# Attention with the sinks as a 193rd score column, probabilities scaled by VectorE and GpSimd, and three packed transposes a unit

## The chip, the cores and the metric

The kernel runs on the 8 cores of one Trainium2 chip. Each core computes 128 of the 1,024 tokens; no data passes between cores. The metric is the device time of the slowest core in microseconds (us), lower is better.

## The reference

The reference is a decoder of two layers, a retention layer and a sliding-window attention layer, each followed by a gated MLP with a short convolution (`conv_ffn`). Only the attention changes:

```python
def swa_sink_attention(h, w_q, w_o, sinks, k_band, v_band, bias, mask):
    q = (h @ w_q).reshape(B, NB, BLOCK, SWA_KV_HEADS, SWA_GROUP, SWA_HEAD_DIM)
    s = jnp.einsum('bnqhgd,bnkhd->bnhgqk', q, k_band) * (SWA_HEAD_DIM ** -0.5)
    s = jnp.where(mask[None, :, None, None], s + bias[None, None], -jnp.inf)
    m = jnp.maximum(jnp.max(s, axis=-1, keepdims=True), sink)
    e = jnp.exp(s - m)
    p = e / (jnp.sum(e, axis=-1, keepdims=True) + jnp.exp(sink - m))
    o = jnp.einsum('bnhgqk,bnkhd->bnqhgd', p, v_band)
    return o.reshape(B, S, SWA_HEADS * SWA_HEAD_DIM) @ w_o
```

There are 16 query heads of 64 dimensions on 4 key/value heads; a query sees the last 128 keys. A sink is one more score of each head, which takes part in the maximum and in the sum but has no value vector.

## The kernel before, in words

Every engine has a hand-written program in its own order; semaphores join them. Weights arrive as tiles of 512 KB over SyncE's queue (L486). In the second layer the projections for the queries (L921), the attention's output (`out_product`, L993) and the MLP's up-projection (L848) take the landed tile itself in float32; the MLP's down-projection takes tiles that ScalarE (L1082) and VectorE (L1434) split in two, and TensorE waits for these.

A core holds 130 queries: 128 of its own and 2 ahead of them (the halo, which the later convolution needs). Attention is cut into 9 units. Eight have 64 queries of four heads, as two columns of tiles: partitions are 2 heads by 64 queries, and beside each other lie two more heads with 192 keys each, so a unit's scores are 128x384. Unit 5 (`HALO_AT`) is the halo: 2 queries by 16 heads, 32 partitions by 130 keys.

The units go through the engines in these orders:
- TensorE: in step s, `scores(s + 4)`, `probs_turned(s)`, `weighted(s - 1)`. The first four `scores` stand between the query projections. `probs_turned` (L959) multiplies the unnormalised exponentials, used as the stationary operand, with a diagonal of the reciprocal sums, so it turns and scales in one; it has two products of 128 keys and two of 64 keys. `weighted` (L986) multiplies with the values. Before unit 0 stand three fillers `keep_clock` (L753). In step 7, 8 output products follow, after step 8 four more, then `weighted(8)` and the rest.
- VectorE: `soft_in(0..2)`, then in step s `soft_out(s)` and `soft_in(s + 3)`. `soft_in` adds the bias (L1893), takes the maximum (L1899), joins the sink to it (L1900) and gets the sink's distance from it (L1901). `soft_out` adds the sink's exponential to the sum (L1907), takes the reciprocal (L1908) and writes the diagonal (L1911).
- ScalarE: in step s, `exponentials(s + 2)` (L1342, one for each of the two head columns, and L1344 for the sinks), `probs_out(s)` (L1353, two copies of the turned probabilities out of PSUM), `attended_out(s - 1)` (L1357).
- GpSimd: nothing but four small copies for the halo's queries (`q_halo`, L2027), which `scores(5)` waits for; in the MLPs it multiplies (L2009) and subtracts (L2011).

Values are turned to token-major order by 10 transposes (L933, L934, L937) right after the first query projection; three copies of ScalarE (L1368 to L1371) take them out, and unit 0's scores wait for that. `bias_masked` (L1851 to L1855) prepares the bias tables on VectorE in the middle of the first layer's down-projection. A float32 product stands as two records in the trace, a transpose as one.

## Time and profile before

| | us |
|---|---|
| median of 3 runs | 888.75 (888.49 to 889.22) |
| the profiled execution | 887.88 |
| its span on the slowest core (core 0) | 886.0 |
| spans of all cores | 879.0 to 886.0 |
| TensorE matmul busy, core 0 | 831.0 (94%) |
| VectorE busy | 632.4 (71%) |
| ScalarE busy | 380.8 (43%) |
| GpSimd busy | 117.3 (13%) |

A matmul's busy time contains its latency, and overlaps the next one's: what a stream of them costs is read from start to start. The granted clock stands as a share of 2.4 GHz, so 0.50 is 1.2 GHz. The attention stage of core 0 runs from about 718 to 744 us.

### The profile page before, as it was taken

The page shows a single profiled execution, that of the slowest core. Times are in us where ns is not written, and L with a number is a line of the kernel's source. Part 1 is how long each engine was busy: PE and PEld are TensorE (multiplying, and loading weights), DVE is VectorE, ACT ScalarE, POOL GpSimd, SP SyncE. Part 2 cuts the span into 40 slices and gives each one's busy share as a digit, 9 for nine tenths or more (in the row PEclk, how much of TensorE's full clock was granted, in tenths as well). Part 3 has the DMA queues.
Part 4 walks back from the last instruction along what each step waited for, and adds up shares of the span by engine and source line. Part 5 has one row for each costly group of instructions (what it writes and reads, how often), then busy time and mean ns, then how long its engine had stood idle before and what let it go on. Part 6 is the DMA issues. An engine that isn't in the chain of part 4 may idle for free.

```text
span 886.0 us, 15573 instructions; the slowest of 8 cores (879.0 to 886.0 us)
## 1 busy us (share of the span) xinstructions
PE 831.0 (94%) x6223; PEld 770.8 (87%) x6223; DVE 632.4 (71%) x1057; ACT 380.8 (43%) x701; POOL 117.3 (13%) x127
## 2 busy tenths in 40 slices
PE   4389999999999999999988999999999999999997
PEld 2277998888899999899986999999997878899975
DVE  2885875877957775797876999999876362543377
ACT  2355560313332223334355666665543463333365
POOL 0000000000000000000003555553002100122210
PEclk9699999999999999999998999999998998999999
DMA  8998773345257676977781788887963333488895
GB/s 241 345 307 249 233 218 105 130 141 169 72 193 229 220 240 186 302 258 217 209 295 32 247 272 268 274 272 237 337 235 95 120 120 106 164 265 292 291 308 191
DMA packets 58165, 192.45 MB, mean 217 GB/s; under 512 B 6172, under 2 KB 12653, under 8 KB 57838
## 3 DMA queue, kind: packets, MB, share of 16 engines
q1 hardware_dynamic: 49712, 177.67, 62.0%
q10 hardware_dynamic: 8382, 13.80, 5.4%
q8 instruction: 49, 0.80, 0.4%
q14 instruction: 22, 0.18, 0.1%
HBM read 187.72 MB, written 3.72 MB: 216 GB/s over the span
## 4 chain that ended last, share of the span: by engine, by line
PE 59%; DVE 18%; DMA 9%; issue 7%; ACT 4%; POOL 1%; SPq 1%; ACTq 0%; DVEq 0%; POOLq 0%
PE ps L503 13%; PE ps L504 13%; PE ps L505 13%; PE ps L848 9%; DMA raw<-in_stream 7%; DVE w_split L1434 3%; ACT w_split L1082 2%; DVE raw L1417 2%; PE ps L993 2%; DMA raw_first<-in_stream 2%; PE ps L921 2%; DVE raw_first L1417 1%; PE ps L567 1%; POOL small L1962 1%; PE ps L765 1%
## 5 line engine op out<-in xcount | busy, mean ns | idle before, releaser
L1434 DVE TENSOR_TENSOR w_split<-raw,w_split 128x1024 fp32r<-128x1024 f32 x164 | 208.6, 1277 | 55.0 <-ACT w_split L1082 53.9
L1082 ACT ACTIVATE w_split<-raw 128x1024 fp32r<-128x1024 f32 x164 | 172.5, 1056 | 148.0 <-DMA raw<-in_stream 103.6
L503 PE MATMUL ps<-tokens,w_split 128*128 128x260 f32 (+1 forms) x448 | 146.0, 326 | 13.5 <-DVE tokens L1492 11.5
L505 PE MATMUL ps<-tokens,w_split 128*128 128x260 f32 (+1 forms) x448 | 143.0, 319 | 0.0
L504 PE MATMUL ps<-tokens,w_split 128*128 128x260 f32 (+1 forms) x448 | 142.5, 318 | 0.0
L1417 DVE SCALAR_TENSOR_TENSOR raw<-raw,c_row 128x1024 f32<-128x1024 f32 x96 | 117.0, 1224 | 21.8 <-DMA raw<-in_stream 21.7
L503 PE MATMUL ps<-h_layer,w_split 128*128 128x260 f32 x384 | 110.3, 287 | 4.9 <-POOL h_layer L1998 4.9
L504 PE MATMUL ps<-h_layer,w_split 128*128 128x260 f32 x384 | 108.5, 282 | 0.0
L505 PE MATMUL ps<-h_layer,w_split 128*128 128x260 f32 x384 | 108.5, 282 | 0.0
L503 PEld LDWEIGHTS ps<-tokens,w_split 128*128 128x128 f32 x448 | 86.5, 193 | 22.7 <-issue 11.1
L504 PEld LDWEIGHTS ps<-tokens,w_split 128*128 128x128 f32 x448 | 86.7, 194 | 6.0
L1962 POOL TENSOR_TENSOR small<-small 65x4 f32<-65x4 f32 (+3 forms) x13 | 12.9, 996 | 593.9 <-DVE small L1456 326.2
L505 PEld LDWEIGHTS ps<-tokens,w_split 128*128 128x128 f32 x448 | 86.3, 193 | 5.3
L848 PEld LDWEIGHTS ps<-h_own,raw 128*128 128x128 f32 x704 | 79.2, 190 | 0.6 <-issue 0.5
L848 PE MATMUL ps<-h_own,raw 128*128 128x130 f32 x704 | 79.3, 274 | 0.0
L503 PEld LDWEIGHTS ps<-h_layer,w_split 128*128 128x128 f32 x384 | 72.3, 188 | 7.3 <-POOL h_layer L1998 6.4
L504 PEld LDWEIGHTS ps<-h_layer,w_split 128*128 128x128 f32 x384 | 72.2, 188 | 0.1
L503 PE MATMUL ps<-scores,w_split 128*128 128x260 f32 (+1 forms) x256 | 72.3, 283 | 0.0
L505 PEld LDWEIGHTS ps<-h_layer,w_split 128*128 128x128 f32 x384 | 72.2, 188 | 0.0
L504 PE MATMUL ps<-scores,w_split 128*128 128x260 f32 (+1 forms) x256 | 72.2, 282 | 0.0
L505 PE MATMUL ps<-scores,w_split 128*128 128x260 f32 (+1 forms) x256 | 72.1, 281 | 0.0
L1842 DVE SCALAR_TENSOR_TENSOR conv<-ps,cols,conv 128x259 f32<-128x259 f32 (+1 forms) x88 | 36.5, 415 | 46.6 <-ACT conv L1292 46.6
(242 smaller groups left out, 1678.4 us busy)
## 6 DMA issues: line engine op xcount, KB each, us to landing
raw<-in_stream SPq DMA_DIRECT2D x312, 512.0 KB, 5.4
raw_first<-in_stream SPq DMA_DIRECT2D x16, 512.0 KB, 16.6
raw<-in_xt SPq DMA_DIRECT2D x8, 512.0 KB, 5.0
x_keys<-in_x ACTq DMA_DIRECT2D x2, 1528.0 KB, 17.8
gs_dram<-spare ACTq DMA_DIRECT2D x16, 130.0 KB, 4.7
silu_g<-gs_dram ACTq DMA_DIRECT2D x1, 2080.0 KB, 10.5
x_keys<-in_x SPq DMA_DIRECT2D x1, 1040.0 KB, 12.5
qtab<-in_qtab ACTq DMA_DIRECT2D x1, 1040.0 KB, 9.7
```

Of the source, the lines that this page charges most:

```text
L503: pe.matmul(o, wh, xh, start=first, stop=False)
L504: pe.matmul(o, wh, xl, start=False, stop=False)
L505: return pe.matmul(o, wl, xh, start=False, stop=last)
L567: last = pe.matmul(bank(4 + part)[:, 0:NH // 2], mean_d, key_sq[:, k, c:c + NH // 2], start=(half == 0 and k == 0), stop=(half == 1 and k ...
L848: return pe.matmul(bank(i % 4)[:, 0:OWN], w[:, k, :], h_own[:, k, :], start=(k == 0), stop=(k == KT - 1))
L921: last = pe.matmul(bank(i % 4)[:, 0:OWN], w[:, k, :], h3[:, k, :], start=(k == 0), stop=(k == KT - 1))
L993: return pe.matmul(bank(WO_BANK[d])[:, 0:OWN], w_whole(N_WO + d)[:, k, :], o1[:, k, :], start=(k == 0), stop=(k == KT - 1))
L1082: act.activation(split(m)[:, 0, :], landed(act, PLACE[m]), ACT.Copy).then_inc(w_hi, 1)
L1417: v.scalar_tensor_tensor(r, r, 1.0, c_row, ALU.mult, ALU.mult, accum_out=mods[:, u:u + 1]).then_inc(unit_used, 1)
L1434: v.tensor_tensor(split(m)[:, 1, :], landed(v, PLACE[m]), split(m)[:, 0, :].bitcast(F32), ALU.subtract).then_inc(raw_used, 1)
L1842: link(v.scalar_tensor_tensor(dst[:, 1:], src[:, :n_tok - 1], w[1], dst[:, 1:], ALU.mult, ALU.add))
L1962: gp.tensor_tensor(dst[0:wide, 0:parts], src[0:wide, 0:parts], power[0:wide, 0:parts], ALU.pow).then_inc(rs_ready, 1)
```

## The change

The sink's score is copied as a 193rd column into the bias tables (once, in `bias_masked`), and the matching PSUM column is set to zero, so that the addition, the maximum and the exponential with its sum take the sink along; four small operations a unit go. VectorE now scales the first head column's exponentials (128x192) into `probs` and GpSimd the second's, both after the reciprocal. TensorE turns the 384 packed columns of `probs` with three 128x128 transposes in place of four products; the middle one has 64 keys of either head column, so the values are turned into a layout to match: 20 operations on halves of the partitions in place of 10, five copies in place of three, two of them on VectorE. ScalarE takes the turned probabilities out with one copy of 384 columns in place of two of 256. In steps 1 to 8 `hold_clock` issues one-pass fillers (128x512, fp32r) ahead of the wait for the probabilities: one each, three each in steps 5 and 6. The core of the diff (indentation cut; the halo's products, views and semaphore names left out):

```diff
@@ -929,40 +935,50 @@
         pe.wait_ge(kv_out, 4)
         for b in range(2):
             for t in range(2):
-                at = K_AT[b]
-                pe.transpose(bank(4)[:, 256 * b + P * t:256 * b + P * t + P], VTt[:, t, at:at + P], ident)
-                pe.transpose(bank(5)[0:KB - P, 256 * b + P * t:256 * b + P * t + P],
-                             VTt[:, t, at + P:at + KB], ident)
+                at, to = K_AT[b], HD * (2 * b + t)
+                low, high = slice(0, HD), slice(HD, P)
+                pe.transpose(bank(4)[:, to:to + HD], VTt[low, t, at:at + P], ident[low, low])
+                pe.transpose(bank(5)[:, to:to + HD], VTt[high, t, at + HD:at + KB], ident[high, high])
+                pe.transpose(bank(4)[low, 256 + to:256 + to + HD], VTt[low, t, at + P:at + KB], ident[low, low])
+                pe.matmul(bank(5)[high, 256 + to:256 + to + HD], VTt[high, t, at:at + HD], ident[high, high],
+                          start=True, stop=True)
         for t in range(2):
-            last = pe.transpose(bank(6)[0:HALO, P * t:P * t + P], VTt[:, t, HK_AT:K_AT[0]], ident)
+            pe.transpose(bank(6)[0:HALO, P * t:P * t + P], VTt[:, t, HK_AT:K_AT[0]], ident)
+            last = pe.transpose(bank(7)[:, HD * t:HD * t + HD], VTt[high, t, K_AT[0]:K_AT[0] + P], ident[high, high])
         last.then_inc(v_turned, 1)
+def hold_clock(n, b):
+    w = G2[:, 0, :]
+    for _ in range(n):
+        pe.matmul(bank(b), w[:, 0:P], w[:, 0:512], start=True, stop=True)
 def probs_turned(s):
     if s == 0:
         pe.wait_ge(q1_out, 6)
     elif s > 1:
-        pe.wait_ge(pt_out, 2 * s - 2)
+        pe.wait_ge(pt_out, turned_count(s - 2))
     if s == 0:
         keep_clock(3, 0)
+    else:
+        hold_clock(3 if s in (HALO_AT, HALO_AT + 1) else 1, s % 2)
     pe.wait_ge(sc_prob, s + 1)
+    own, to = probs[:, s % 2], bank(s % 2)
     if s == HALO_AT:
-        pe.matmul(turned_bank(s, 0)[0:P, 0:2 * QH], st_halo[0:2 * QH, HALO:HK], rden[0:2 * QH, s % 2, 0:2 * QH],
-                  start=True, stop=True)
-        pe.matmul(turned_bank(s, 1)[0:HALO, 0:2 * QH], st_halo[0:2 * QH, 0:HALO], rden[0:2 * QH, s % 2, 0:2 * QH],
-                  start=True, stop=True).then_inc(pt_done, 1)
+        heads = ident[0:2 * QH, 0:2 * QH]
+        pe.transpose(to[0:P, 0:2 * QH], own[0:2 * QH, HALO:HK], heads)
+        pe.transpose(to[0:HALO, 2 * QH:4 * QH], own[0:2 * QH, 0:HALO], heads).then_inc(pt_done, 1)
         return
-    for j in range(2):
-        wide = P if j == 0 else KB - P
-        for n in range(2):
-            at = KB * n + P * j
-            last = pe.matmul(turned_bank(s, j)[0:wide, P * n:P * n + P], st[:, s % 4, at:at + wide],
-                             rden[:, s % 2, P * n:P * n + P], start=True, stop=True)
+    for j in range(3):
+        if j == 1:
+            pe.wait_ge(sc_prob_pool, pool_count(s))
+        last = pe.transpose(to[:, P * j:P * j + P], own[:, P * j:P * j + P], ident)
     last.then_inc(pt_done, 1)
 def weighted(s):
-    pe.wait_ge(pt_out, 2 * s + 2)
+    pe.wait_ge(pt_out, turned_count(s))
     if s < 2:
         pe.wait_ge(q1_out, 7 + s)
     else:
@@ -971,22 +987,24 @@
...
     t, _, b = unit(s)
-    for j in range(2):
-        rows = P if j == 0 else KB - P
-        for n in range(2):
-            last = pe.matmul(bank(2 + s % 2)[HD * n:HD * n + HD, 0:P],
-                             vtok[0:rows, j, b, P * t + HD * n:P * t + HD * n + HD],
-                             pT[0:rows, s % 2, j, P * n:P * n + P], start=(j == 0), stop=(j == 1))
-    last.then_inc(pv_done, 1)
+    to = bank(2 + s % 2)
+    keys_of = pT[:, s % 2]
+    pe.matmul(to[0:HD, 0:P], vtok[:, 0, 0, b, t], keys_of[:, 0:P], start=True, stop=False)
+    pe.matmul(to[HD:P, 0:P], vtok[:, 1, 0, b, t], keys_of[:, 2 * P:3 * P], start=True, stop=False)
+    pe.matmul(to[0:HD, 0:P], vtok[0:HD, 0, 1, b, t], keys_of[0:HD, P:2 * P], start=False, stop=True)
+    pe.matmul(to[HD:P, 0:P], vtok[HD:P, 1, 1, b, t], keys_of[HD:P, P:2 * P], start=False,
+              stop=True).then_inc(pv_done, 1)
 def out_product(d, k):
@@ -1338,19 +1356,21 @@
     act.wait_ge(sc_max, s + 1)
     rows, heads = (2 * QH, 1) if s == HALO_AT else (P, 2)
     for n in range(heads):
-        e = st_halo[0:rows] if s == HALO_AT else st[:, s % 4, KB * n:KB * n + KB]
-        act.activation(e, e, ACT.Exp, bias=stat[0:rows, s % 4, 1, n:n + 1],
-                       accum_out=stat[0:rows, s % 4, 2, n:n + 1])
-    act.activation(stat[0:rows, s % 4, 3, 0:heads], stat[0:rows, s % 4, 3, 0:heads], ACT.Exp).then_inc(sc_exp, 1)
+        e = st_halo[0:rows] if s == HALO_AT else st[:, s % 4, (KB + 1) * n:(KB + 1) * n + KB + 1]
+        last = act.activation(e, e, ACT.Exp, bias=stat[0:rows, s % 4, 1, n:n + 1],
+                              accum_out=stat[0:rows, s % 4, 2, n:n + 1])
+    last.then_inc(sc_exp, 1)
 def probs_out(s):
     act.wait_ge(pt_done, s + 1)
     if s > 1:
         act.wait_ge(pv_done, s - 1)
-    wide = 2 * QH if s == HALO_AT else 2 * P
-    for j in range(2):
-        rows = slice(0, P if j == 0 else HALO if s == HALO_AT else KB - P)
-        act.activation(pT[rows, s % 2, j, 0:wide], turned_bank(s, j)[rows, 0:wide], ACT.Copy).then_inc(pt_out, 1)
+    own = bank(s % 2)
+    if s == HALO_AT:
+        act.activation(pT[:, s % 2, 0:2 * QH], own[:, 0:2 * QH], ACT.Copy).then_inc(pt_out, 1)
+        act.activation(pT[0:HALO, s % 2, 2 * QH:4 * QH], own[0:HALO, 2 * QH:4 * QH], ACT.Copy).then_inc(pt_out, 1)
+    else:
+        act.activation(pT[:, s % 2], own[:, 0:3 * P], ACT.Copy).then_inc(pt_out, 1)
 def attended_out(s):
     act.wait_ge(pv_done, s + 1)
@@ -1848,10 +1869,12 @@
     v.wait_ge(bias_in, 16 * 6)
     v.wait_ge(kmask_in, 16)
     v.wait_ge(sink_in, 16)
-    link(v.tensor_scalar(nsink, nsink, -1.0, None, ALU.mult))
+    link(v.tensor_copy(st_halo[0:2 * QH, HK:HK + 1], nsink[0:2 * QH, 8:9]))
+    for b in range(2):
+        link(v.tensor_copy(biasm[b][:, :, KB:KB + 1], nsink[:, 0:8].unsqueeze(2)))
     both = kmask[:, 0:2 * KB].rearrange("p (b c) -> p b c", b=2)
-    link(v.tensor_tensor(bias_late, bias, both[:, 1:2, :].to_broadcast([P, 8, KB]), ALU.add))
-    link(v.tensor_tensor(bias, bias, both[:, 0:1, :].to_broadcast([P, 8, KB]), ALU.add))
+    link(v.tensor_tensor(bias_late[:, :, 0:KB], bias[:, :, 0:KB], both[:, 1:2, :].to_broadcast([P, 8, KB]), ALU.add))
+    link(v.tensor_tensor(bias[:, :, 0:KB], bias[:, :, 0:KB], both[:, 0:1, :].to_broadcast([P, 8, KB]), ALU.add))
     link(v.tensor_tensor(bias_halo[0:2 * QH], bias_halo[0:2 * QH], kmask[0:2 * QH, 2 * KB:], ALU.add))
 for i in range(2 * FT + 1):
@@ -1878,39 +1901,39 @@
 for i in range(4):
     feed(N_KV + i + 2)
+v.wait_ge(v_tok, 4)
+for n in range(2):
+    rows = slice(HD * n, HD * n + HD)
+    link(v.tensor_copy(vtok[rows, n, 1].rearrange("p b t c -> p (b t c)"), bank(4 + n)[rows, 256:512]))
+v.memset(ps.rearrange("p (b c) -> p b c", b=8)[:, 4:8, KB:KB + 1], 0.0).then_inc(v_tok, 1)
+v.wait_ge(v_tok, 5)
 def soft_in(s):
     v.wait_ge(sc_done, s + 1)
     if s == HALO_AT:
         rows, heads = slice(0, 2 * QH), 1
-        e = st_halo[rows]
-        v.tensor_tensor(e, bank(score_at(s))[rows, 0:HK], bias_halo[rows], ALU.add).then_inc(sc_out, 1)
-        sinks, spread = nsink[rows, 8:9], e.unsqueeze(1)
+        v.tensor_tensor(st_halo[rows, 0:HK], bank(score_at(s))[rows, 0:HK], bias_halo[rows], ALU.add).then_inc(sc_out, 1)
+        e = st_halo[rows].unsqueeze(1)
     else:
         rows, heads = slice(0, P), 2
-        e = st[:, s % 4]
+        e = st[:, s % 4].rearrange("p (n c) -> p n c", n=2)
         if s >= 4:
-            v.wait_ge(pt_done, s - 3)
-        v.tensor_tensor(e.rearrange("p (n c) -> p n c", n=2),
-                        bank(score_at(s), 2).rearrange("p (n x) -> p n x", n=2)[:, :, 0:KB],
+            v.wait_ge(sc_prob_pool, pool_count(s - 4))
+        v.tensor_tensor(e, bank(score_at(s), 2).rearrange("p (n x) -> p n x", n=2)[:, :, 0:KB + 1],
                         unit_heads(biasm[unit(s)[2]], s), ALU.add).then_inc(sc_out, 1)
-        sinks, spread = unit_heads(nsink, s), e.rearrange("p (n c) -> p n c", n=2)
     v.wait_ge(sc_out, s + 1)
-    m, nm, ds = (stat[rows, s % 4, a, 0:heads] for a in (0, 1, 3))
-    link(v.tensor_reduce(m, spread, AX.X, ALU.max, negate=True))
-    link(v.tensor_tensor(nm, m, sinks, ALU.min))
-    v.tensor_tensor(ds, nm, sinks, ALU.subtract).then_inc(sc_max, 1)
+    v.tensor_reduce(stat[rows, s % 4, 1, 0:heads], e, AX.X, ALU.max, negate=True).then_inc(sc_max, 1)
 def soft_out(s):
     rows, heads = (2 * QH, 1) if s == HALO_AT else (P, 2)
     den = stat[0:rows, s % 4, 0, 0:heads]
     v.wait_ge(sc_exp, s + 1)
-    link(v.tensor_tensor(den, stat[0:rows, s % 4, 2, 0:heads], stat[0:rows, s % 4, 3, 0:heads], ALU.add))
-    link(v.reciprocal(den, den))
+    v.reciprocal(den, stat[0:rows, s % 4, 2, 0:heads]).then_inc(sc_den, 1)
+    v.wait_ge(sc_den, s + 1)
     if s > 1:
         v.wait_ge(pt_done, s - 1)
-    v.tensor_tensor(rden[0:rows, s % 2, 0:heads * rows].rearrange("p (n c) -> p n c", n=heads),
-                    ident[0:rows, 0:rows].unsqueeze(1).to_broadcast([rows, heads, rows]),
-                    den.unsqueeze(2).to_broadcast([rows, heads, rows]), ALU.mult).then_inc(sc_prob, 1)
+    e, wide = (st_halo[0:rows], HK) if s == HALO_AT else (st[:, s % 4], KB)
+    v.tensor_scalar(probs[0:rows, s % 2, 0:wide], e[:, 0:wide], den[:, 0:1], None, ALU.mult).then_inc(sc_prob, 1)
@@ -2018,6 +2041,16 @@
 gp.memset(q_halo, 0.0).then_inc(halo_zero, 1)
 gp.wait_ge(halo_zero, 1)
+def probs_scaled(s):
+    gp.wait_ge(sc_den, s + 1)
+    if s > 1:
+        gp.wait_ge(pt_done, s - 1)
+    gp.tensor_tensor(probs[:, s % 2, KB:2 * KB], st[:, s % 4, KB + 1:2 * KB + 1],
+                     stat[:, s % 4, 0, 1:2].to_broadcast([P, KB]), ALU.mult).then_inc(sc_prob_pool, 1)
+probs_scaled(0)
+gp.wait_ge(sc_prob_pool, 1)
 gp.wait_ge(q1_out, KT)
 for t in range(2):
     for n in range(2):
@@ -2025,6 +2058,10 @@
         for_heads = q_halo[rows, t].rearrange("p (i t r a n) -> p t n a r i", i=2, t=2, r=2, a=2)[:, t, n]
         own = qT[rows, GQ * t:GQ * t + GQ, 0:HALO].rearrange("p (a r) i -> p a r i", a=2)
         gp.tensor_copy(for_heads, own).then_inc(halo_set, 1)
+gp.wait_ge(halo_set, 4)
+for s in range(1, UNITS):
+    if s != HALO_AT:
+        probs_scaled(s)
 end_roots(OWN // QB)
 ffn(1, N_UP1, OWN)
```

## Rows read from the trace of the kernel before

**Rows 1.** Start of three instructions on core 0's TensorE, by timeline: start, duration, line
```profile
720.36 1.18 PE L959 MATMUL ps<-root_den,soft 128*128 128x128 f32 x7
721.28 0.32 PE L986 MATMUL ps<-probs_turned,v_tokens 128*64 128x128 f32 x1
...
722.50 1.18 PE L959 MATMUL ps<-root_den,soft 128*128 128x128 f32 x7
```

**Rows 2.** Groups, core 0, 719.9 to 728.5 us: busy us, mean ns | idle before, releaser
```profile
L1353 ACT ACTIVATE probs_turned<-ps 128x256 f32<-128x256 f32 x5 | 1.9, 384 | 3.2 <-PE ps L959 3.2
...
L1899 DVE TENSOR_REDUCE small<-soft 128x2 f32<-128x384 f32 x3 | 1.7, 553 | 0.1
L1911 DVE TENSOR_TENSOR root_den<-tab,small 128x256 f32<-128x256 f32 x3 | 1.3, 425 | 0.1
...
L1893 DVE TENSOR_TENSOR soft<-ps,bias 128x384 f32<-128x384 f32 x2 | 1.1, 554 | 0.8 <-PE ps L959 0.8
...
L1908 DVE RECIPROCAL small<-small 128x2 f32<-128x2 f32 x3 | 0.5, 166 | 0.1
```

**Rows 3.** Timeline of core 0's TensorE at the halo unit and behind it
```profile
728.57 0.40 PE L950 MATMUL ps<-root_den,soft_halo 32*128 32x32 f32 x2
...
730.80 1.15 PE L959 MATMUL ps<-root_den,soft 128*128 128x128 f32 x7 [0.95 <-DVE root_den L1911]
```

**Rows 4.** Windows of core 0: length, busy by engine, then granted clock, DMA share, GB/s
```profile
732.00:733.00 1.00, 1.00 (x17) 0.92 (x16) 0.50 (x2) 0.82 (x3) 0.00 (x0) 1.00 0.00 0
733.00:734.00 1.00, 1.00 (x8) 0.78 (x8) 0.00 (x0) 0.01 (x1) 0.00 (x0) 0.57 0.08 16
...
739.00:740.00 1.00, 1.00 (x6) 0.97 (x5) 0.00 (x0) 0.00 (x0) 0.00 (x0) 0.51 0.00 0
```

**Rows 5.** Matmuls of two lines, core 0: count, ns min/median/max, first and last start
```profile
L959 PE MATMUL ps<-root_den,soft x64: 272/275/476, 718.7 to 740.5; 128*128 128x128 f32 x32, 128*64 128x128 f32 x32
...
L993 PE MATMUL ps<-attn_out,raw x128: 272/275/586, 735.6 to 756.0; 128*128 128x130 f32 x128
```

**Rows 6.** The same two lines on core 2
```profile
L959 PE MATMUL ps<-root_den,soft x64: 272/275/377, 720.1 to 738.7; 128*128 128x128 f32 x32, 128*64 128x128 f32 x32
...
L993 PE MATMUL ps<-attn_out,raw x128: 272/275/378, 735.9 to 754.2; 128*128 128x130 f32 x128
```

**Rows 7.** Span and mean granted clock of core 2
```profile
core 2: 883.9 us, clock 0.974
```

**Rows 8.** Timeline of core 0's TensorE at the turned values and at unit 0's scores
```profile
700.07 0.27 PE L933 MATMUL ps<-tab,v_window 128*128 128x128 f32 x1
...
701.16 5.54 PE L921 MATMUL ps<-h_queries,raw 128*128 128x130 f32 x48
706.62 0.56 PE L898 MATMUL ps<-k_window,q_own 64*64 64x192 f32 x8
707.11 2.06 PE L921 MATMUL ps<-h_queries,raw 128*128 128x130 f32 x16
```

**Rows 9.** Two one-pass products of 512 columns that follow each other, core 0, timeline
```profile
851.68 0.40 PE L1060 MATMUL ps<-w_split,gated_ffn 128*128 128x512 f32 x1
851.91 0.39 PE L1061 MATMUL ps<-w_split,gated_ffn 128*128 128x512 f32 x1
```

**Rows 10.** GpSimd's product of 130 columns in the MLP, core 0, timeline
```profile
801.37 0.46 POOL L2009 TENSOR_TENSOR conv<-conv 128x130 f32<-128x130 f32 x1 [1.97 <-DVE conv L1843]
```

**Rows 11.** Around the bias tables, core 0: VectorE, then TensorE, timeline
```profile
650.17 0.17 DVE L1851 TENSOR_SCALAR nsink<-nsink 128x9 f32<-128x9 f32 x1
...
657.14 0.39 PE L503 MATMUL ps<-gated_ffn,w_split 128*128 128x260 f32 x1 [0.92 <-DVE w_split L1434]
```

**Rows 12.** What TensorE waited for on core 2, 718 to 745 us: total, times, longest
```profile
PE ps L959 <- DVE root_den L1911: 1.0, 1, 1.0
```

**Rows 13.** GpSimd's product later, and what VectorE ran then, core 0, timeline
```profile
844.82 1.44 POOL L2009 TENSOR_TENSOR conv<-conv 128x130 f32<-128x130 f32 x1 [2.46 <-DVE conv L1843]
...
844.72 1.23 DVE L1434 TENSOR_TENSOR w_split<-raw,w_split 128x1024 fp32r<-128x1024 f32 x1
```

More of the change, by code:

```diff
@@ L276, in trunk @@
         o_sq = view("ret_sq", s_at, 14776, 4 * W).rearrange("p (t c) -> p t c", t=4)
-        bias = view("bias", s_at, 11448, 8 * KB).rearrange("p (h c) -> p h c", h=8)
-        kmask = view("kmask", s_at, 11448 + 8 * KB, 2 * KB + HK)
-        bias_late = view("bias_late", s_at, 13504, 8 * KB).rearrange("p (h c) -> p h c", h=8)
-        bias_halo = view("bias_halo", s_at, 15040, HK)
+        bias = view("bias", s_at, 11448, 8 * (KB + 1)).rearrange("p (h c) -> p h c", h=8)
+        kmask = view("kmask", s_at, 11448 + 8 * (KB + 1), 2 * KB + HK)
+        bias_late = view("bias_late", s_at, 13512, 8 * (KB + 1)).rearrange("p (h c) -> p h c", h=8)
+        bias_halo = view("bias_halo", s_at, 15064, HK)
         biasm = [bias, bias_late]
@@ L285, in trunk @@
         qT = view("q_own", s_at, 7184, KT * OWN).rearrange("p (k c) -> p k c", k=KT)
[L286 to L288 removed]
+        vtok = view("v_tokens", s_at, 8224, 2 * 512).rearrange("p (n j b t c) -> p n j b t c", n=2, j=2, b=2, t=2)
+        pT = view("probs_turned", s_at, 9248, 2 * 3 * P).rearrange("p (q c) -> p q c", q=2)
+        probs = view("probs", s_at, 10016, 2 * 2 * KB).rearrange("p (q c) -> p q c", q=2)
         ms_row = view("ms_row", ktab_at, 0, W)
@@ L304, in trunk @@
         v_halo = view("v_halo", spare_at, 64, 256)
-        st_halo = view("soft_halo", spare_at, 320, HK)
+        st_halo = view("soft_halo", spare_at, 320, HK + 1)
+        v_first = view("v_tokens_halo", spare_at, 456, P).rearrange("p (t c) -> p t c", t=2)
         raw_places = [raw[:, r, :] for r in range(3)] + [
@@ L347, in attended, with turned_count, pool_count @@
             return o1[:, at:at + 2, HALO + AQ * b:HALO + AQ * b + AQ]
-        def turned_bank(s, j):
-            return bank(s % 2)[:, 2 * P * j:2 * P * j + 2 * P]
+        def turned_count(s):
+            return s + 1 + (1 if s >= HALO_AT else 0)
+        def pool_count(s):
+            return s + 1 - (1 if s >= HALO_AT else 0)
         def weighted_bank(s):
@@ L402, in trunk @@
         sc_done, sc_out, sc_max, sc_exp, sc_prob = (sem(n) for n in ("sc_done", "sc_out", "sc_max", "sc_exp", "sc_prob"))
+        sc_den, sc_prob_pool = sem("sc_den"), sem("sc_prob_pool")
         pt_done, pt_out, pv_done, pv_out = (sem(n) for n in ("pt_done", "pt_out", "pv_done", "pv_out"))
@@ L892, in scores @@
                 if s == 0:
-                    pe.wait_ge(v_tok, 3)
+                    pe.wait_ge(v_tok, 5)
                 own = HALO + AQ * b
@@ L973, in weighted @@
                             rows = P if j == 0 else HALO
-                            v_rows = vtok[:, 0, 0] if j == 0 else v_halo
-                            heads = pT[0:rows, s % 2, j, 0:2 * QH].rearrange("p (i t r a n) -> p t n a r i", i=2, t=2, r=2, a=2)
+                            at = 2 * QH * j
+                            heads = pT[0:rows, s % 2, at:at + 2 * QH].rearrange("p (i t r a n) -> p t n a r i", i=2, t=2, r=2, a=2)
                             for n in range(2):
-                                last = pe.matmul(bank(2 + s % 2)[HD * n:HD * n + HD, 8 * t:8 * t + 8],
-                                                 v_rows[0:rows, P * t + HD * n:P * t + HD * n + HD], heads[:, t, n],
+                                own = v_first[:, t] if n else vtok[:, 0, 0, 0, t]
+                                if j == 1:
+                                    own = v_halo[0:rows, P * t + HD * n:P * t + HD * n + HD]
+                                last = pe.matmul(bank(2 + s % 2)[HD * n:HD * n + HD, 8 * t:8 * t + 8], own, heads[:, t, n],
                                                  start=(j == 0), stop=(j == 1))
@@ L1243, in _ @@
                             act.wait_ge(w_done, N_V)
-                        act.dma_start(bias[AQ * h:AQ * h + AQ, 4 * t - 8:4 * t - 4, :], bias_rows(h, t - 2)).then_inc(bias_in, 16)
+                        act.dma_start(bias[AQ * h:AQ * h + AQ, 4 * t - 8:4 * t - 4, 0:KB], bias_rows(h, t - 2)).then_inc(bias_in, 16)
             def y_take(end, d):
@@ L1879, in _ @@
                 feed(N_KV + i + 2)
+            v.wait_ge(v_tok, 4)
+            for n in range(2):
+                rows = slice(HD * n, HD * n + HD)
+                link(v.tensor_copy(vtok[rows, n, 1].rearrange("p b t c -> p (b t c)"), bank(4 + n)[rows, 256:512]))
+            v.memset(ps.rearrange("p (b c) -> p b c", b=8)[:, 4:8, KB:KB + 1], 0.0).then_inc(v_tok, 1)
+            v.wait_ge(v_tok, 5)
             def soft_in(s):
```

11 lines of the change are left out of this document (4 added, 7 removed).

## The prediction

> **What bounds the kernel now.** I read the list of cores first, then the page's chain, then core 0's timeline over the attention stage, its groups by form, and windows of 1 us for the clock. Outside attention the chain of work runs on TensorE's products nearly everywhere, and the change touches them in two places only. Inside attention TensorE repeats a pattern: from one unit's L959 to the next is 722.50 - 720.36 = 2.14 us, in which the L959 products take 721.28 - 720.36 = 0.92 us and `weighted` with the next `scores` the other 1.22 us [rows 1]. It is not alone. VectorE's work for a unit is L1893 0.55, L1899 0.55, L1911 0.43, and four small ones at L1908's 0.17 (L1900, L1901, L1907 and L1908 itself) [rows 2], in all 2.2 us. Two engines are thus full with the same period, so relieving one alone would give nothing. ScalarE is not full: it stood idle for 3.2 us in five units before its copies [rows 2]. At the halo unit TensorE runs short of work and waits 0.95 us for VectorE's diagonal [rows 3].
>
> Soon after that wait the clock falls: it is still 1.00 at 732 to 733 us, 0.57 in the next microsecond and 0.51 at 739 to 740 [rows 4], so for about 7 us the array runs at 1.2 GHz. From the first L959 to the last L993 core 0 takes 756.0 - 718.7 = 37.3 us [rows 5]; core 2, where the clock does not fall there, takes 754.2 - 720.1 = 34.1 us [rows 6]. The fall costs 3.2 us. Without it core 0's span would be 886.0 - 3.2 = 882.8, and core 2, with 883.9, would be the slower of the two [rows 7]. That is a ceiling: a cure for the clock alone gives 886.0 - 883.9 = 2.1 us.
>
> **The change, part by part.**
>
> **TensorE in the units.** Removed: eight times 0.92 us = 7.4 us [rows 1], and 0.4 us of the halo's products [rows 3]. Added: a transpose is one record instead of two, and ten of them took 701.16 - 700.07 = 1.09 us, 0.11 each [rows 8]; three a unit are 0.33 us, 2.6 us for eight units, and 0.2 us for the halo. Fillers: six steps with one and two with three are 12; one 512-column pass to the next is 851.91 - 851.68 = 0.23 us [rows 9], so 2.8 us. They stand ahead of the wait and would be free in a step that waits, but by the next paragraph no step does. The 0.95 us idle goes [rows 3]. `weighted` keeps its shapes, so 1.22 us stays. Sum: 7.4 + 0.4 + 0.95 - 2.6 - 0.2 - 2.8 = 3.1 us gained. The period becomes 1.22 + 0.33 + 0.23 = 1.78 us.
>
> **Does VectorE keep up?** L1900, L1901 and L1907 go (0.5 us), and the diagonal gives way to a 128x192 product with a column. No row has that form: the bounds are a small operation's 0.17 and the diagonal's 0.43 [rows 2]; I take 0.35, since it has three quarters of the diagonal's elements. A unit then needs 0.55 + 0.55 + 0.17 + 0.35 = 1.6 us, and the halo less. That is under TensorE's 1.78, where before VectorE was the slower of the two, so the wait at the halo doesn't come back. Next late after TensorE is VectorE, by less than 0.2 us a unit.
>
> **GpSimd.** 130 columns take 0.46 us when it is alone [rows 10], so 192 take about 0.68. It starts with VectorE's product, ends some 0.3 us after it, and only the second and third transposes wait for it. Since VectorE gains 0.2 us a unit on TensorE and starts in front, this is covered from the third unit on; without the cover it would be 0.3 us a unit. Scaling unit 0 (0.68 us) now precedes the `q_halo` copies, which `scores(5)` waits for; before that stand the three fillers of `keep_clock` and unit 0's transposes, so I take no cost, and 0.7 us at most. The waits on pt_done and sc_prob_pool have nothing but the next units' scaling behind them on GpSimd; on VectorE a wait on GpSimd for buffer `st` refers to a unit four steps back.
>
> **ScalarE** loses an exponential and does one 384-column copy for two; it was not the bound. Nothing.
>
> **The values.** This part costs. TensorE stands in the query projections without a gap there, so each added microsecond moves everything behind. 1.09 us for ten full-width transposes [rows 8] become 20 operations (24 records) on 64 rows and 64 or 128 columns, which alternate between two shapes of tile. Bound below: half-width work runs in pairs on different rows, and the cost is about that of before, +0.2 us. What alternating costs shows at unit 0's scores: 8 records of 192 columns on four quarters of the array, two in a row on each, would be 2 x 0.16 us, and take 707.11 - 706.62 = 0.49 [rows 8]; so about 0.08 for each change in or out. With some 16 to 20 changes that is 1.4 us. Bound above: no pairs, 24 x 0.11 = 2.6 us plus 1.4, so +2.9. I take +1.6, in the middle, since both pairing and changes are seen. VectorE's two copies and the clearing of the PSUM column follow ScalarE's four; unit 0's scores come 706.62 - 701.16 = 5.5 us after the transposes [rows 8], and VectorE has nothing else then: no cost.
>
> **The bias tables.** One small operation becomes three, +0.4 us with gaps at 0.17 to 0.2 each [rows 11]. They stand in a stretch in which VectorE runs without a gap until TensorE waits 0.92 us for a split tile [rows 11]. So the 0.4 us goes through, if nothing in between takes it up: +0.0 to +0.4, taken as +0.4.
>
> **Sum.** -3.1 + 1.6 + 0.4 = -1.1 us of work. Without a fall of the clock in attention core 2 ends at 883.9 - 1.1 = 882.8 and core 0 at 882.8 - 1.1 = 881.7. The slowest core gains 886.0 - 882.8 = 3.2 us. The profiled execution took 887.88 us, 1.9 more than its span; it becomes 884.7. The median before lies 0.87 above the profiled one, so the forecast is 885.5 us.
>
> **Does the clock stay?** I take it that it does. Before, five units at full pace went by and the clock was still full at 732 us [rows 4]; the fall came after the one wait of 0.95 us and the thin halo step [rows 3]. Now this wait is gone, and fillers of three passes stand where the halo's little work was. Against it: a transpose is less work than two products, and a unit has 0.33 us of them.
>
> The Trainium skill ("TensorE: Matmul & The Clock Gate", Part 4, PE-mode transpose) says that transposes don't count as busy for the clock as products do. No row before settles it, as ten in 1.09 us are too few. By that rule the fillers must carry the stage, and the third rival below would be the likelier.
>
> **The rivals.**
>
> 1. Forecast: work as summed, no fall. 885.5, by the bounds of the values (-1.4, +1.3) and of the bias tables (-0.4), and 0.3 us either way for the transposes and fillers: 883.4 to 887.1. Chance 0.62.
>
> 2. The clock falls as before, on the same cores, since what makes it fall is not the wait. Then core 0 ends at 886.0 - 1.1 = 884.9, and the time is 887.65; if also on core 2, 883.9 + 3.2 - 1.1 = 886.0, 888.75. For it: on core 2 the same wait stood [rows 12] and the clock stayed, so the wait alone is not the cause. Against it: the wait precedes each fall. About 887.8, chance 0.17.
>
> 3. Slower: transposes hold the clock less than the products did, and it is at 1.2 GHz for most of the attention stage. 7 us low cost 3.2, so it costs a little under half its length. Against core 0's 882.8 - 1.1 = 881.7 the loss must pass 886.0 - 881.7 = 4.3 us: the low stretch decides from about 9.4 us on. The stage is about 17 us from unit 1 to the last output products; a low stretch of 14 us costs 6.4 us, core 0 ends at 888.1 and the time is 890.9. Chance 0.11.
>
> 4. GpSimd and VectorE block each other. At 844.82 GpSimd's 130 columns took 1.44 us instead of 0.46, as they began just after VectorE's L1434, which reads two operands in SBUF and took 1.23 [rows 10, 13]. Both new products are released by the same reciprocal. If VectorE is first, GpSimd ends 0.35 later, still covered. If GpSimd is first each time and VectorE stands 0.68 us, its unit takes 2.43 us, the period of before plus 0.3; over the five units from the second to the sixth 1.5 us are lost where 1.8 and the idle time were to be won, while the last two units keep 1.0: attention costs 0.5 more, and with 1.6 and 0.4 it is +2.5. Core 2 then ends at 886.4, the time is 889.1, and with the clock falling as before 891.2. The Trainium skill ("SBUF — State Buffer", Who interferes with whom) says that whichever starts first holds the shared pair of ports for its whole instruction; the trace agrees with 1.44 against 0.46. Against it: VectorE waits only for its own reciprocal, and nothing in the rows says that GpSimd would hear of it first. Chance 0.10.
>
> That the change does not do what it says has no case of its own: rivals 3 and 4 are its forms.
>
> **How the numbers follow.** About 0.2%, 1.8 us, is what a measurement of this kernel can tell from no change: faster is below 887.0. Faster takes 0.57 of the forecast and 0.03 of the second: 0.60. The same takes 0.05, 0.14 and 0.06 of the fourth: 0.25. Slower is the third and 0.04 of the fourth: 0.15. The range reaches from 883.2, a little under the forecast's low end, to 889.2, so that it takes in the second case and the milder half of the fourth; what is left out, the third and the rest of the fourth and some of the low side, is about 0.2. The forecast's own range is 883.4 to 887.1.
>
> **What would show it.** In the profile after: L959's successor with three records of 0.11 us, and 1.7 to 1.9 us from unit to unit (2.1 or more: rival 4, with VectorE's product or GpSimd's far over 0.7 us); no wait of TensorE for VectorE behind the halo; granted clock 1.00 in every window to the last L993 on all cores (rival 2: 0.5 for some 7 us; rival 3: for more than 9); first L959 to last L993 about 31.0 us where it was 34.1; from the first turned value to the first transpose of the probabilities 1.6 us more than the 718.7 - 700.07 = 18.6 of before [rows 5, 8]; and TensorE's wait at 657 us 1.3 instead of 0.92. It would be wrong if the turned values cost 3 us, or if the fall of the clock moved to the boundary behind attention, which is thin in work as well.

## The result, and the profile after

| | before | after |
|---|---|---|
| median of 11 runs each, same chip, us | 889.92 | 886.81 |
| ratio, after to before | | 0.9971 (0.9960 to 0.9981) |
| the profiled execution, us | 887.88 | 887.05 |
| its span, us (all cores) | 886.0 (879.0 to 886.0) | 885.3 (877.2 to 885.3) |

Some executions take some 10 us or more longer, with a lower granted clock on two or more cores; the ratios leave these slow ones out (three of the eleven before, one of the eleven after), the medians in the table do not, and the profile of experiment 9 is of such a one, though both stages read from it have the clock at 1.00. The changed kernel is 0.29% faster, 2.6 us of 890; a second measurement beside the experiments gave 0.9964 (0.9951 to 0.9978). The single profiled executions differ less, as each is one draw of how far the eight cores lag behind each other before attention. So the stages are compared, core by core, and not the spans.

TensorE's timeline of core 0 after; to be held against [rows 1, 3, 9]. Columns as there.

```profile
726.49 0.49 PE L976 MATMUL ps<-tab,probs 128*128 128x128 f32 x3
726.90 0.32 PE L1003 MATMUL ps<-probs_turned,v_tokens 128*64 128x128 f32 x1
...
727.97 0.50 PE L954 MATMUL ps<-gated_ffn 128*128 128x512 f32 x1
728.30 0.49 PE L976 MATMUL ps<-tab,probs 128*128 128x128 f32 x3
...
730.11 0.49 PE L976 MATMUL ps<-tab,probs 128*128 128x128 f32 x3
...
731.27 0.96 PE L954 MATMUL ps<-gated_ffn 128*128 128x512 f32 x3
...
733.91 0.49 PE L976 MATMUL ps<-tab,probs 128*128 128x128 f32 x3
```

The period is 728.30 - 726.49 = 1.81 us, then 1.81 again, where it was 2.14. Three transposes lead to `weighted` after 0.41 us instead of 0.92. No row behind the halo unit has a wait for VectorE.

The turned probabilities (L976, before L959) and the output products (L1011, before L993) by core 0's first and last start, and windows over the three stages (projections to first transpose; to the last output product; to the MLP):

```profile
L976 PE MATMUL ps<-tab,probs x24: 270/272/273, 723.4 to 739.0; 128*128 128x128 f32 x24
...
L1011 PE MATMUL ps<-attn_out,raw x128: 272/275/378, 736.7 to 754.6; 128*128 128x130 f32 x128
```

```profile
699.30:723.40 24.10, 24.10 (x201) 20.50 (x200) 6.77 (x17) 7.46 (x26) 1.84 (x6) 0.93 0.54 169
723.40:754.60 31.20, 30.82 (x286) 24.84 (x285) 14.21 (x37) 16.65 (x62) 3.02 (x6) 1.00 0.34 99
754.60:763.60 9.00, 7.82 (x46) 6.23 (x46) 5.66 (x22) 2.20 (x7) 1.38 (x2) 0.81 0.40 144
```

Attention takes 754.6 - 723.4 = 31.2 us with the clock at 1.00, and 31.2 or 31.3 on all eight cores. Before, it was 34.1 on three cores and 37.0 to 38.6 on the five with a fall of the clock (cores 0 and 2 stand in [rows 5, 6]). But the first window has a clock of 0.93. Core 1's has not:

```profile
697.00:719.40 22.40, 22.40 (x201) 18.81 (x200) 6.76 (x17) 7.47 (x26) 1.84 (x6) 1.00 0.54 176
```

From the first query projection to the first turned probabilities it was 20.4 us on every core before; now it is 22.4 on four cores and 24.0 or 24.1 on the other four (0, 3, 4 and 6). Core 0's windows of 2 us show where:

```profile
702.00:704.00 2.00, 2.00 (x18) 1.31 (x16) 0.00 (x0) 0.00 (x0) 0.00 (x0) 1.00 0.84 268
704.00:706.00 2.00, 2.00 (x11) 1.93 (x12) 0.00 (x0) 0.00 (x0) 0.00 (x0) 0.62 0.01 2
706.00:708.00 2.00, 2.00 (x12) 2.00 (x11) 0.00 (x0) 0.39 (x2) 0.00 (x0) 0.53 0.00 0
708.00:710.00 2.00, 2.00 (x21) 2.00 (x20) 0.91 (x3) 1.10 (x5) 0.00 (x0) 1.00 0.58 199
```

The clock falls right behind the turned values, which the timeline of the same core shows; before they were ten records in 1.09 us [rows 8]:

```profile
701.21 0.27 PE L940 MATMUL ps<-tab,v_window 64*128 64x64 f32 x1
701.22 0.27 PE L941 MATMUL ps<-tab,v_window 64*128 64x64 f32 x1
701.32 0.22 PE L942 MATMUL ps<-tab,v_window 64*64 64x64 f32 x1
701.47 0.33 PE L943 MATMUL ps<-tab,v_window 64*64 64x64 f32 x2
701.73 0.28 PE L940 MATMUL ps<-tab,v_window 64*128 64x64 f32 x1
...
703.27 0.27 PE L946 MATMUL ps<-tab,v_window 128*2 128x128 f32 x1
703.47 0.27 PE L947 MATMUL ps<-tab,v_window 64*128 64x64 f32 x1
...
704.08 5.16 PE L927 MATMUL ps<-h_queries,raw 128*128 128x130 f32 x29
```

They take 704.08 - 701.21 = 2.87 us. L940 and L941, on different rows, start 0.01 us apart; the four lines L940 to L943 together take 0.52 us, four times over. Not all 20 operations work on half the partitions: two of the last four, L946, use all 128, and these four follow each other every 0.20 us.

VectorE and GpSimd, core 0's timeline, at units 0, 3 and 4:

```profile
720.95 0.32 DVE L1936 TENSOR_SCALAR probs<-soft,small 128x192 f32<-128x192 f32 x1
...
721.05 0.57 POOL L2049 TENSOR_TENSOR probs<-soft,small 128x192 f32<-128x192 f32 x1 [28.30 <-DVE small L1931]
...
725.47 0.67 DVE L1936 TENSOR_SCALAR probs<-soft,small 128x192 f32<-128x192 f32 x1
725.52 0.51 POOL L2049 TENSOR_TENSOR probs<-soft,small 128x192 f32<-128x192 f32 x1 [1.02 <-DVE small L1931]
...
727.37 0.15 DVE L1931 RECIPROCAL small<-small 128x2 f32<-128x2 f32 x1
727.56 0.66 DVE L1936 TENSOR_SCALAR probs<-soft,small 128x192 f32<-128x192 f32 x1
...
729.19 0.14 DVE L1931 RECIPROCAL small<-small 32x1 f32<-32x1 f32 x1
```

At unit 0 GpSimd's product starts 0.10 us behind VectorE's: VectorE's takes 0.32 us and GpSimd's 0.57. At unit 3 it starts 0.05 us behind: VectorE's takes 0.67 and GpSimd's 0.51. All eight cores show the same two cases. VectorE then has a unit in 1.82 us, from reciprocal to reciprocal (727.37 to 729.19): again as long as TensorE's.

TensorE's wait for a split tile around the bias tables, [rows 11] before, from the waits of core 0 between 600 and 756 us:

```profile
PE ps L509 <- DVE w_split L1455: 1.2, 1, 1.2
```

### The profile page after: what moved, and what is told of

Read it like the earlier page. It is cut to its first block, busy times and chain, and to the rows that moved or that the text cites. A ratio compares the mean times of both kernels' runs of the same rounds, so it can differ in the third digit from the quotient of the medians.

```text
span 885.3 us, 15513 instructions; the slowest of 8 cores (877.2 to 885.3 us)
## 1 busy us (share of the span) xinstructions
PE 831.3 (94%) x6207; PEld 768.6 (87%) x6207; DVE 630.0 (71%) x1035; ACT 378.4 (43%) x685; POOL 120.7 (14%) x135
## 4 chain that ended last, share of the span: by engine, by line
PE 64%; DVE 16%; DMA 7%; issue 6%; ACT 4%; POOL 1%; SPq 1%; DVEq 0%; POOLq 0%; ACTq 0%
PE ps L509 15%; PE ps L510 15%; PE ps L511 14%; PE ps L854 8%; DMA raw<-in_stream 5%; DVE w_split L1455 3%; DVE raw L1438 2%; ACT w_split L1100 2%; PE ps L927 2%; PE ps L1011 2%; DMA raw_first<-in_stream 2%; DVE raw_first L1438 1%; PE ps L573 1%; POOL small L1985 1%; PE ps L771 1%
```

## The experiments

Every ratio is to the kernel before, measured beside it on the same chip; experiments 1, 2, 4 and 5 ran on one chip, 3, 6, 7 and 8 on a second, 9 on a third. "Stage" is the time from the first turned probabilities to the last output product, "projections" the time from the first query projection to the first turned probabilities. The changed kernel has 31.2 and 22.4 (24.0 with a fall), the kernel before 34.1 (37.0 to 38.6) and 20.4.

**1. Without the fillers.**

```diff
-                else:
-                    hold_clock(3 if s in (HALO_AT, HALO_AT + 1) else 1, s % 2)
```

> The changed kernel without its 12 fillers in steps 1 to 8. From the first turned probabilities to the last output product the changed kernel takes 31.2 us on every core, at full clock. Theory: the fillers keep the clock up, and cost less than 12 x 0.23 = 2.8 us, since VectorE needs 1.8 us a unit too. Without them TensorE waits some 0.2 us in each unit, the clock falls in the attention stage on most cores, and the stage takes 32 to 35 us there; the time is 1 to 3 us above the changed kernel's. Rival: transposes and products alone hold the clock (only the 0.95 us wait had been the cause of the fall). Then the stage is 28.5 (fillers were pure cost) to 30.7 us (VectorE sets the pace), and the time is 0.5 to 2.7 us below.

Ratio to the kernel before 0.9933 (0.9912 to 0.9954). The stage is 28.2 or 28.3 us on all eight cores, at full clock. Core 0, source and window:

```profile
L974 PE MATMUL ps<-tab,probs x24: 272/273/329, 722.6 to 735.3; 128*128 128x128 f32 x24
...
L1009 PE MATMUL ps<-attn_out,raw x128: 272/275/378, 733.2 to 750.9; 128*128 128x130 f32 x128
```

```profile
722.60:750.90 28.30, 27.71 (x275) 22.72 (x274) 14.10 (x37) 16.13 (x62) 3.02 (x6) 1.00 0.36 122
```

The theory falls, and the rival holds at its lower end: in the changed kernel the 12 fillers are not what keeps the clock up and they hide behind no wait, so they cost 31.2 - 28.3 = 2.9 us. Units came every 1.54 us (timeline of core 0):

```profile
725.12 0.55 PE L974 MATMUL ps<-tab,probs 128*128 128x128 f32 x3
726.66 0.55 PE L974 MATMUL ps<-tab,probs 128*128 128x128 f32 x3
...
730.63 0.52 PE L974 MATMUL ps<-tab,probs 128*128 128x128 f32 x3 [0.21 <-DVE probs L1934]
```

VectorE, at 1.8 us a unit, is the slower one here, but it starts ahead: its product for unit 0 begins 2.4 us before the transposes that take it (720.20 to 722.61 in the timelines of core 0), its product for unit 6 still 0.8 us before (729.82 to 730.63). There TensorE waits for it for the first and only time, 0.21 us, and the clock stays.

**2. The sink column alone**, in the kernel before: 193 columns through addition, maximum and exponential, products with the diagonal as before. Its core:

```diff
-                link(v.tensor_reduce(m, spread, AX.X, ALU.max, negate=True))
-                link(v.tensor_tensor(nm, m, sinks, ALU.min))
-                v.tensor_tensor(ds, nm, sinks, ALU.subtract).then_inc(sc_max, 1)
+                v.tensor_reduce(stat[rows, s % 4, 1, 0:heads], e, AX.X, ALU.max, negate=True).then_inc(sc_max, 1)
...
-                link(v.tensor_tensor(den, stat[0:rows, s % 4, 2, 0:heads], stat[0:rows, s % 4, 3, 0:heads], ALU.add))
-                link(v.reciprocal(den, den))
+                link(v.reciprocal(den, stat[0:rows, s % 4, 2, 0:heads]))
```

> The kernel before with the sinks as a 193rd score column and nothing else of the change (products with the diagonal stay, values as before, no fillers). It takes three small operations a unit from VectorE and one from ScalarE; the bias tables cost VectorE 0.4 us more. Theory: two engines were full, so the period stays at TensorE's 2.14 us; the wait of 0.95 us at the halo goes to under 0.3, and the stage goes from 34.1 to about 33.3 us. If the wait was what let the clock fall, no core shows a fall in attention and the time is 1 to 3 us below the kernel before. Rival: the clock falls without the wait as well (thin work at the halo is enough), five cores keep about 36.5 us, and the time moves by less than 1 us.

Ratio 0.9954 (0.9935 to 0.9974). The stage is 33.2 or 33.3 us on all eight cores, and the clock does not fall in it. Core 0's window of the stage, and TensorE's only wait in it, the last one:

```profile
720.90:754.20 33.30, 32.79 (x316) 27.91 (x315) 13.39 (x38) 17.65 (x70) 0.00 (x0) 1.00 0.29 96
```

```profile
PE ps L993 <- ACT attn_out L1357: 0.4, 1, 0.4
```

The stage is as expected to 0.1 us: about 0.85 us of waiting gone from it, and with it the fall of the clock on five cores. The time fell by about 4.1 us by the ratio, more than the 1 to 3 expected; its interval, 2.3 to 5.8, overlaps them.

**3. The sink column with the wait put back.** Two repeats of unit 8's maximum delay VectorE's diagonal for unit 6:

```diff
+                for _ in range(2 if s == UNITS - 1 else 0):
+                    link(v.tensor_reduce(stat[rows, s % 4, 1, 0:heads], e, AX.X, ALU.max, negate=True))
                 v.tensor_reduce(stat[rows, s % 4, 1, 0:heads], e, AX.X, ALU.max, negate=True).then_inc(sc_max, 1)
```

> The kernel before with the sink column (no core of that run showed a fall of the clock in attention, and TensorE did not wait at the halo) plus two repeats of unit 8's maximum on VectorE (0.6 us each, same result), so that TensorE waits about 1.1 us behind the halo unit, as it did 0.95 us in the kernel before. Theory: that wait lets the clock fall; 3 to 7 of 8 cores show about 6.7 us at 1.2 GHz there and a stage of 37 to 38 us; the others take 34.4 us. Rival: the wait is harmless, something else of the sink column keeps the clock up; all cores at 34.4 us and full clock.

Ratio 1.0001 (0.9988 to 1.0013): the whole gain of the sink column is gone. Core 4's waits and windows:

```profile
PE ps L959 <- DVE root_den L1912: 1.3, 1, 1.3
```

```profile
720.00:730.00 10.00, 8.68 (x92) 6.31 (x85) 6.99 (x20) 7.49 (x33) 0.00 (x0) 0.95 0.00 0
730.00:740.00 10.00, 10.00 (x60) 8.68 (x60) 0.50 (x2) 1.75 (x6) 0.00 (x0) 0.54 0.01 2
```

Six cores fall (stage 37.5 to 39.0 us), two don't (34.4 and 34.5). The halo's thin step, with its few small products, stands in experiment 2 as in this one; only the wait differs for TensorE. So in this stage one wait of about a microsecond makes the difference: without it no core falls, with it most do. Two things are not shown: whether the wait would do it away from the thin step, as it was never put elsewhere, and why two cores with the same 1.3 us of waiting keep their clock.

**4. The kernel before with the fillers alone.**

```diff
                 if s == 0:
                     keep_clock(3, 0)
+                else:
+                    hold_clock(3 if s in (HALO_AT, HALO_AT + 1) else 1, s % 2)
```

> The kernel before with the same 12 fillers and nothing else of the change. Theory: the period goes from 2.14 to about 2.37 us and the stage from 34.1 (core without a fall) to about 35.5 to 36.0 us on all cores, with no fall of the clock; against 37.2 on the cores with a fall. The slowest core hardly changes: -1.5 to +1.5 us. Rival: fillers do not keep the clock, so that five cores take 38.5 us or more and the time rises by 1.5 to 2.5 us.

Ratio 0.9988 (0.9973 to 1.0003), no difference that can be told. Stage 36.1 us on all eight cores at full clock. So here the fillers did keep the clock up, and the wait for VectorE behind the halo is gone with them: 34.1 + 12 x 0.23 is 36.9, and 36.1 was measured. They only trade 2.0 us on every core for 3.1 on most.

**5. The values turned in groups.** First by the shape of the tile (the loop of experiment 6 without its last split):

> The changed kernel with the 20 operations that turn the values sorted by the shape of their tiles, so that the shape changes 4 times instead of about 20. They took 2.87 us in the changed kernel, 1.09 in the kernel before. Theory: changes of shape cost about 0.08 us each, so they take 1.3 to 1.7 us now, the gap from the first query projection to the first turned probabilities goes from 22.4 to about 21.1 us, and the time falls by 1 to 1.5 us; if thin work there also pulled the clock down on four cores of the changed kernel (3.4 us at 1.2 GHz), that fall goes too and the gain is up to 3 us. Rival: each record costs its 0.11 us whatever the order; then 2.5 us or more stay and nothing changes.

Ratio 0.9947 (0.9927 to 0.9967). Projections 21.8 us on all eight cores (22.4), and none shows a fall there. The values take 702.66 - 700.29 = 2.37 us; the timeline of core 0 shows what is left:

```profile
700.29 0.38 PE L939 MATMUL ps<-tab,v_window 128*2 128x128 f32 x2
700.60 0.27 PE L941 MATMUL ps<-tab,v_window 64*128 64x64 f32 x1
...
700.84 0.22 PE L941 MATMUL ps<-tab,v_window 64*128 64x64 f32 x1
...
700.90 0.22 PE L946 MATMUL ps<-tab,v_window 64*64 64x64 f32 x1
...
701.12 0.32 PE L947 MATMUL ps<-tab,v_window 64*64 64x64 f32 x2
701.38 0.24 PE L946 MATMUL ps<-tab,v_window 64*64 64x64 f32 x1
701.55 0.33 PE L947 MATMUL ps<-tab,v_window 64*64 64x64 f32 x2
```

The 0.50 us gained is all from one kind of change. In the changed kernel the last four transposes alternated between all 128 rows and 64 of them, at 0.20 us each, 0.81 in all (703.27 to 704.08 above). Here the two of all rows come first and take 700.60 - 700.29 = 0.31 us, and the other two (L944) run beside the rest at no cost. The other sixteen operations take 2.06 us in either order. For them the change of shape from L941 to L946, both on 64 rows, costs 0.06 us like any neighbour. What costs is that L946 and L947, a transpose and a product of the same shape, alternate: 0.17 and 0.26 us, where experiment 6 has them at about 0.06 and 0.15 each by itself, so about 0.1 us for a change of kind. The theory holds for changes between all rows and half of them, fails for changes between tiles on half the rows, and lacked the change of kind.

**6. Groups by kind too, and no fillers.**

```diff
+                    for t in range(2):
+                        pe.transpose(bank(6)[0:HALO, P * t:P * t + P], VTt[:, t, HK_AT:K_AT[0]], ident)
+                    for at, to, t in each:
+                        pe.transpose(bank(4)[:, to:to + HD], VTt[low, t, at:at + P], ident[low, low])
+                        pe.transpose(bank(5)[:, to:to + HD], VTt[high, t, at + HD:at + KB], ident[high, high])
...
+                    for at, to, t in each:
+                        pe.transpose(bank(4)[low, 256 + to:256 + to + HD], VTt[low, t, at + P:at + KB], ident[low, low])
+                    for at, to, t in each:
+                        last = pe.matmul(bank(5)[high, 256 + to:256 + to + HD], VTt[high, t, at:at + HD], ident[high, high],
+                                         start=True, stop=True)
```

> The changed kernel without the fillers of steps 1 to 8 and with the values turned in groups: first all on 64 rows by 128 columns, then the four transposes of 64 by 64, then the four products of 64 by 64, which in the run before still alternated with the transposes and took 0.2 us at each change. Theory: the values cost about 1.4 us instead of 2.87, so that first query projection to first turned probabilities is 20.8 to 21.2 us (22.4 changed kernel, 21.8 in the run with the first grouping), and the attention stage 28.3 us, with no fall of the clock in either; the time is 4 to 5 us below the changed kernel's less what falls at the boundary behind, ratio to the kernel before about 0.991. Rival: the two removals together thin the work and the clock falls in attention or the projections; then 1.7 to 3.3 us come back.

Ratio 0.9908 (0.9891 to 0.9925), the lowest of all versions: a median of 881.86 us where the kernel before has 890.32. The values end after 703.87 - 702.34 = 1.53 us on core 0:

```profile
702.34 0.38 PE L939 MATMUL ps<-tab,v_window 128*2 128x128 f32 x2
...
702.95 0.22 PE L946 MATMUL ps<-tab,v_window 64*64 64x64 f32 x1
...
703.00 0.22 PE L946 MATMUL ps<-tab,v_window 64*64 64x64 f32 x1
...
703.26 0.68 PE L948 MATMUL ps<-tab,v_window 64*64 64x64 f32 x8
703.87 2.39 PE L927 MATMUL ps<-h_queries,raw 128*128 128x130 f32 x19
```

The four products (8 records) take 703.87 - 703.26 = 0.61 us, 0.15 each. Projections 20.9 or 21.0 us, stage 28.2 or 28.3, no fall in either on any core.

**7. VectorE scales both halves**, no fillers, values as in the changed kernel; GpSimd's `probs_scaled` and the fillers go as well (not shown below).

```diff
                 v.tensor_scalar(probs[0:rows, s % 2, 0:wide], e[:, 0:wide], den[:, 0:1], None, ALU.mult).then_inc(sc_prob, 1)
+                if s != HALO_AT:
+                    v.tensor_scalar(probs[:, s % 2, KB:2 * KB], e[:, KB + 1:2 * KB + 1], den[:, 1:2], None,
+                                    ALU.mult).then_inc(sc_prob_pool, 1)
```

> The changed kernel without fillers and with both halves of the probabilities scaled by VectorE (two instructions of 128x192); GpSimd does nothing there. Without contention one takes 0.32 us, as at unit 0 of the changed kernel, against 0.66 beside GpSimd. Theory: VectorE needs 2 x 0.32 instead of 0.66 us a unit, so GpSimd's share saves VectorE nearly nothing: the stage is 28.3 us within 0.4 and the time that of the run without fillers within noise. Rival: the two instructions cost 0.4 us a unit more than the one, VectorE sets the pace at about 2.0 us a unit and the stage is 30 us or more.

Ratio 0.9923 (0.9899 to 0.9947). The stage is 28.1 us on seven cores and 28.2 on one, 0.1 less than with GpSimd. VectorE's groups on core 6:

```profile
L1934 DVE TENSOR_SCALAR probs<-soft,small 128x192 f32<-128x192 f32 x7 | 2.2, 320 | 0.2
...
L1936 DVE TENSOR_SCALAR probs<-soft,small 128x192 f32<-128x192 f32 x7 | 2.2, 314 | 0.0
```

Two of 0.32 us are as long as one of 0.66 beside GpSimd: its share of the scaling brings nothing.

**8. The changed kernel again.**

> The changed kernel itself, beside the others on the same chip. Ratio to the kernel before 0.996 to 0.998 as measured first; attention stage 31.2 us on all cores at full clock; 22.4 us from the first query projection to the first turned probabilities, 24.0 on some 2 to 5 cores on which the clock falls while the values are turned.

Ratio as told above; stage 31.2 or 31.3 us, projections 22.3 or 22.4 on six cores, 24.0 and 24.1 on two.

**9. Experiments 6 and 7 together.**

> The version with grouped values and without fillers, and with both halves of the probabilities scaled by VectorE (GpSimd idle in the stage). Theory: the three removals add up, as none of them touches another's place: 21.0 us from the first query projection to the first turned probabilities, 28.1 to 28.3 us for the attention stage at full clock on all cores, and a ratio to the kernel before of 0.989 to 0.993, as with GpSimd. Rival: with the values done sooner VectorE becomes the late one, TensorE waits for its second product, and the stage goes to 29 us or more or shows a fall of the clock.

Ratio 0.9921 (0.9896 to 0.9945), which can't be told from experiment 6. Stage 28.1 or 28.2 us, projections 20.9 or 21.0 on all cores.

## Why the prediction was right, and where its steps were off

The direction, the range and the size held: 3.2 us were forecast (885.5 from 888.75), 2.6 measured by the first ratio, 3.2 by the second. The likeliest case came true; the clock did not fall in attention on any core, which ends rivals 2 and 3. That the size came so close is in part luck. The fall behind the values was not in the sum, and the forecast was worked out from the slowest cores of one execution, while core 0's span alone runs from 871.4 to 885.3 us over the eleven executions after. The profiled execution was forecast at 884.7 and took 887.05. By the steps:

- **TensorE in the units.** -3.1 us forecast, 34.1 - 31.2 = -2.9 measured; period 1.78 and 1.81. The parts are confirmed one by one: the sink column gives 0.85 (the wait, summed at 0.95), the transposes 33.3 - 28.3 = 5.0 where 7.4 + 0.4 - 2.6 - 0.2 = 5.0 was summed, and the fillers take back 2.9 where 2.8 was summed.
- **Does VectorE keep up.** The term was mis-sized: 0.35 us for the 128x192 product, which is right alone (0.32) but not beside GpSimd's (0.66). VectorE's unit is 1.82 us, not 1.6, as long as TensorE's. It cost nothing because VectorE starts 2.4 us ahead (720.95 to the first transposes at 723.4) and does not fall behind at equal periods; experiment 1 shows such a lead being used up. The reason I gave, a shorter unit, was not the one.
- **GpSimd.** 0.68 forecast, 0.51 measured. Rival 4 named the contention, but in its first branch had GpSimd slowed: by the profile's starts VectorE was first, 725.47 to 725.52, and it was VectorE that took twice as long. In the second branch VectorE's unit of 2.43 us does not follow from its terms, 1.62 + 0.68 = 2.30, and 1.82 was measured. The contention had no effect on the end, so the rival's times did not come.
- **The values.** +1.6 forecast, 2.87 - 1.09 = +1.8 measured, and +2.0 from the first projection to the first transpose. The size of a change, 0.08 us, was near, but it was put on the wrong changes: the alternation of 64x128 and 64x64 tiles on half the rows costs nothing beyond the 0.06 us of any neighbour, while a change between transpose and product costs about 0.1 and the last four transposes, between all rows and half of them, took 0.20 each where 0.11 was the price before (experiments 5 and 6). And a step was missing: behind this slow stretch the clock fell on four of eight cores (two of eight in experiments 1, 7 and 8), at 1.6 to 1.7 us each, and on none where the operations were grouped (experiments 5, 6 and 9). Core 0, the slowest of the profiled execution, is one of them: 885.3 - 1.7 = 883.6, so without the falls it would still end last, just behind core 5's 883.3.
- **The bias tables.** +0.4 forecast; TensorE's wait went from 0.92 to 1.2 us, so +0.3.
- **Does the clock stay.** Yes, but of the two reasons only the first counts. The wait decides, with the halo's thin step in place either way (experiments 2 and 3); fillers at that step were not needed (experiment 1). Having taken the wait away, the change pays 2.9 us for guarding against it.

The rule of the Trainium skill ("TensorE: Matmul & The Clock Gate", Part 4, PE-mode transpose), that transposes don't count as busy as products do, had the third rival follow if the fillers did not carry the stage. They don't carry it, and the clock stays: three transposes beside eight records of `weighted` and eight of `scores` a unit leave it at 1.00. Behind the turned values, 16 transposes and four products in 2.87 us, it fell on some cores, but not where the same work was grouped in 2.37 or 1.53 us, so this case does not tell whether it was the transposes or the slowness of their order that let it fall.

What stays open: which cores fall after a wait or a thin stretch and which don't. Also the fall at the boundary behind attention, 3.3 to 6.9 us at 1.2 GHz on every core of every profile here: the stretch from the last output product to the MLP takes 8.1 to 10.1 us, up to 1.9 us apart between cores of one execution. Nothing was tried on it.

## What to carry to other kernels

When two engines have the same period, relieve both and add up each from start to start; the sum came within 0.2 us here. A filler is worth its passes only where TensorE would wait: first take the wait away, then run without the fillers, since here they gave back 2.9 of the 5.0 us that the transposes had won. On TensorE put small work of one kind together, and keep what uses all rows apart from what uses half of them: the first was worth 0.84 us here, the second 0.50. And count a second engine's help only after measuring the first beside it.
